# Hybrid decoder layer, head stage: decay projection, tanh and affine one job ahead, state copies one turn later

**Profiler page.** One profiled execution on the slowest core, in us unless ns is written; L12 is line 12 of the kernel. 1 busy time (PEld: TensorE's weight loads), 2 busy tenths in 40 slices (PEclk: granted clock), 3 DMA queues, 4 the chain that ended last, 5 costly groups with the idle time before them and its releaser, 6 DMA issues.

```text
span 1652.2 us, 26175 instructions; the slowest of 8 cores (1619.1 to 1652.2 us)
## 1 busy us (share of the span) xinstructions
PE 1245.0 (75%) x8799; PEld 676.9 (41%) x8920; DVE 688.4 (42%) x1473; ACT 620.0 (38%) x926; POOL 151.9 (9%) x140
## 2 busy tenths in 40 slices
PE   1565666666576666659999978549999999989994
PEld 0243434344353444224444434314444444444443
DVE  0564745546474746462222226752222222114445
ACT  4343434435353534223233355433323332343333
POOL 0010201010111201001221202220000000000000
PEclk9977888888788986779999988669999999999995
DMA  9824040422404052332122262342122211462212
GB/s 280 268 76 154 3 154 28 128 67 89 142 14 155 3 173 90 23 29 71 64 71 71 88 218 103 115 172 86 62 77 77 77 36 37 154 208 89 70 42 82
DMA packets 80225, 163.04 MB, mean 99 GB/s; under 512 B 19808, under 2 KB 42464, under 8 KB 70368
## 3 DMA queue, kind: packets, MB, share of 16 engines
q1 hardware_dynamic: 80096, 161.36, 30.6%
HBM read 134.09 MB, written 27.26 MB: 98 GB/s over the span
## 4 chain that ended last, share of the span: by engine, by line
PE 53%; DMA 14%; issue 11%; DVE 11%; ACT 9%; DVEq 1%; SPq 0%; POOL 0%; ACTq 0%; POOLq 0%
PE PS L337 39%; PE PS L565 8%; DMA arena<-wada 6%; DVE arena L755 5%; DVE arena L754 4%; ACT arena L587 4%; DMA nhs<-arena 2%; PE PS L461 2%; DMA arena<-spT 2%; DMA arena<-xT 1%; ACT arena L634 1%; DMA arena<-wd 1%; DMA arena<-win 1%; DVE arena L760 1%; PE PS L528 1%
## 5 line engine op out<-in xcount | busy, mean ns | idle before, releaser
L337 PE MATMUL PS<-arena 128*128 128x512 bf16 (+1 forms) x4219 | 871.5, 364 | 76.3 <-ACT arena L587 22.4
L337 PEld LDWEIGHTS PS<-arena 128*128 128x128 bf16 x4320 | 394.9, 102 | 494.7 <-issue 140.9
L754 DVE TENSOR_TENSOR arena<-arena,PS 128x512 bf16<-128x512 f32 (+3 forms) x230 | 174.7, 763 | 270.1 <-PE PS L337 247.8
L587 ACT ACTIVATE arena<-arena 128x2048 bf16<-128x2048 f32 (+2 forms) x100 | 177.9, 1783 | 125.5 <-DMA arena<-wada 84.1
L755 DVE SCALAR_TENSOR_TENSOR arena<-arena,PS 128x128 f32<-128x128 f32 (+1 forms) x336 | 137.0, 409 | 202.8 <-ACT arena L701 99.9
L565 PE MATMUL PS<-arena 128*128 128x512 bf16 (+1 forms) x860 | 173.7, 360 | 3.0 <-DVE arena L754 0.9
L755 DVE SCALAR_TENSOR_TENSOR arena<-PS,arena 128x512 f32<-128x512 f32 (+2 forms) x146 | 98.6, 686 | 181.1 <-PE PS L565 101.5
L742 ACT ACTIVATE arena<-PS 128x512 f32<-128x512 f32 (+1 forms) x110 | 58.5, 533 | 220.6 <-PE PS L337 220.6
L378 PE MATMUL PS<-arena 64*128 64x128 bf16 x256 | 15.9, 256 | 142.4 <-ACT arena L595 142.4
L565 PEld LDWEIGHTS PS<-arena 128*128 128x128 bf16 x880 | 80.8, 103 | 81.6 <-issue 7.6
L809 DVE TENSOR_TENSOR_SCAN arena<-arena 128x512 f32<-128x512 f32 (+1 forms) x40 | 42.5, 1063 | 140.0 <-ACT arena L638 139.9
(11 more groups left out here) (69 smaller groups left out, 817.2 us busy)
## 6 DMA issues: line engine op xcount, KB each, us to landing
arena<-wada SPq DMA_DIRECT2D x24, 1024.0 KB, 10.1
arena<-wgu SPq DMA_DIRECT2D x22, 1024.0 KB, 5.6
arena<-win SPq DMA_DIRECT2D x18, 1024.0 KB, 10.9
arena<-xT SPq DMA_DIRECT2D x8, 2048.0 KB, 16.1
arena<-wd SPq DMA_DIRECT2D x16, 704.0 KB, 4.4
nhs<-arena SPq DMA_DIRECT2D x8, 1024.0 KB, 5.5
arena<-wmb SPq DMA_DIRECT2D x8, 1024.0 KB, 4.9
x1s<-arena SPq DMA_DIRECT2D x4, 2048.0 KB, 8.0
```

The lines of the kernel that those rows point to most:

```text
L337: i = e.matmul(out, lhsT=wv[:, k, col:col + 128], rhs=act[:, k, c0:c0 + n], start=k == 0, stop=k == kc - 1)
L587: e.activation(out=wslot(w)[:, :nel], in_=STG[stg_slot[w]][:, :nel], func=AF.Copy).then_inc(s["cast"], 1)
L754: TT = lambda out, in0, in1, op: e.tensor_tensor(out=out, in0=in0, in1=in1, op=op)
```

**Old kernel.**

| what | value |
|---|---|
| median time of the runs | 1657.23 us |
| profiled execution: its time; span of its slowest core | 1653.8 us; 1652.2 us |
| head stage on the slowest core, first and last scan (L809) | 56.3 us and 636.5 us |
| 240 to 340 us: PE, DVE, ACT busy | 65.76, 58.81, 46.57 of 100 us |
| 240 to 340 us: granted TensorE clock | 0.86 |
| ACT L651 (g) waiting for PE, 60 to 640 us | 155.3 us in 39 waits |
| PE L378 (states) waiting for ACT L595 (`copy_kt`), 60 to 640 us | 142.4 us in 31 waits |
| DVE L809 (scan) waiting for ACT L638 (affine), 60 to 640 us | 129.8 us in 31 waits |
| ACT L587 (cast) waiting for the DMA from `wada`, 60 to 640 us | 73.5 us in 7 waits |
| eight matmuls of a g projection at 316.21 us and at 328.24 us | 1.90 us and 3.53 us |

**Reference program.**

```python
u = x * (1 + sc1) + sh1
z_q, z_f, z_i, z_og = columns of u @ w_in
q = silu(z_q)                                   # per head, 128 wide
f = lb + (1.0 - lb) * sigmoid(z_f)              # kernel: C0 + C1 * tanh(z_f / 2)
k, v = 1.0 - f, z_i
# chunkwise, exact per token:
b = cumsum(log(f))                              # kernel: running products of f (PP, RR)
qd, kt = q * exp(b), k * exp(b[-1] - b)
chunk_kv = einsum('bnshk,bnshv->bnhkv', kt, v)
s_next = exp(b[-1])[..., None] * s + chunk_kv   # state from chunk to chunk
o = tril(qd @ kd.T) @ v + qd @ s_starts
o = o * rsqrt(mean(o * o) + RMS_EPS) * hgrn_norm_w * silu(z_og)
```

**Modification.** PE projects f of job 0 ahead of the loop, and in turn `it` it projects q of job `it`, then does the scores of job `it-1`, and then projects f of job `it+1`. ACT follows: tanh and affine of job `it+1` stand behind the eviction of q and ahead of `copy_kt`. The state copies of job `it-2` open ACT's turn `it`; before, those of job `it-1` stood behind the eviction of v. The f projection waits for the q unit of the weights only, and the wait for the v unit moves to the g projection. On DVE `decay` and `mask` change places, and the first scan has one more wait (for the states of job `it-2`). The order of the PSUM ring follows the new order of the projections.

```diff
--- before.py
+++ after.py
@@ -252,10 +252,13 @@
         NRING = 3
         for i in range(8):
             ring("mod", i, "modt", i + 1)
+        ring("f", 0, "th", 1)
         for it in range(NJ + 9):
             if it < NJ:
-                ring("f", it, "th", it + 1)
                 ring("q", it, "qs", it + 1)
+            if it + 1 < NJ:
+                ring("f", it + 1, "th", it + 2)
+            if it < NJ:
                 ring("g", it, "sg", it + 1)
                 ring("v", it, "vt", it + 1)
             if 0 <= it - 2 < NJ:
@@ -432,26 +435,33 @@
             e.wait_ge(s["sct"], 1)
             for i in range(8):
                 mods(i)
+            def decay_in(i):
+                h, t = HJ[i]
+                c0, n = TILES[t]
+                bk = rbank("f", i)
+                unit_ready(UI[("q", h)])
+                if h == 0:
+                    e.wait_ge(s["u"], t + 1)
+                mm8(bk[:, :n], v3(wslot(UI[("q", h)]), 8), 128, UT, c0, n, s["pf"])
+
+            decay_in(0)
             for it in range(NJ + 9):
                 i = it
                 if i < NJ:
                     h, t = HJ[i]
                     c0, n = TILES[t]
-                    wq, wv_ = UI[("q", h)], UI[("v", h)]
-                    qf, vo = v3(wslot(wq), 8), v3(wslot(wv_), 8)
-                    if h == 0:
-                        e.wait_ge(s["u"], t + 1)
-                    bk = rbank("f", i)
-                    unit_ready(wv_)
-                    mm8(bk[:, :n], qf, 128, UT, c0, n, s["pf"])
+                    qf, vo = v3(wslot(UI[("q", h)]), 8), v3(wslot(UI[("v", h)]), 8)
+                    mm8(rbank("q", i)[:, :n], qf, 0, UT, c0, n, s["pq"])
                 if 0 <= it - 1 < NJ:
                     scores(it - 1)
-                if i < NJ:
-                    mm8(rbank("q", i)[:, :n], qf, 0, UT, c0, n, s["pq"])
+                if i + 1 < NJ:
+                    decay_in(i + 1)
                 if 0 <= it - 1 < NJ:
                     states(it - 1)
                 if i < NJ:
-                    mm8(rbank("g", i)[:, :n], vo, 128, UT, c0, n, s["pg"])
+                    bk = rbank("g", i)
+                    unit_ready(UI[("v", h)])
+                    mm8(bk[:, :n], vo, 128, UT, c0, n, s["pg"])
                 if 0 <= it - 2 < NJ:
                     outs(it - 2)
                 if i < NJ:
@@ -623,28 +633,37 @@
             cast_to(UI[("v", 0)])
             e.wait_ge(s["co"], 4)
             e.wait_ge(s["setup"], 5)
+            def decay_f(i):
+                h, t = HJ[i]
+                n = TILES[t][1]
+                e.wait_ge(s["pf"], i + 1)
+                if i >= 2:
+                    e.wait_ge(s["kt"], i - 1)
+                e.activation(out=FA[i % 2][:, :n], in_=PS[RI[("f", i)] % NRING][:, :n], func=AF.Tanh, scale=0.5).then_inc(s["th"], 1)
+                e.wait_ge(s["th"], i + 1)
+                if i >= 2:
+                    e.wait_ge(s["rr"], i - 1)
+                e.activation(out=FF[i % 2][:, :n], in_=FA[i % 2][:, :n], func=AF.Identity, scale=C1[:, h:h + 1], bias=C0[:, h:h + 1]).then_inc(s["fa"], 1)
+
+            decay_f(0)
             for it in range(NJ + 2):
                 i = it
+                if 0 <= it - 2 < NJ:
+                    state_copies(it - 2)
                 if i < NJ:
                     h, t = HJ[i]
                     n = TILES[t][1]
-                    e.wait_ge(s["pf"], i + 1)
-                    if i >= 2:
-                        e.wait_ge(s["kt"], i - 1)
-                    e.activation(out=FA[i % 2][:, :n], in_=PS[RI[("f", i)] % NRING][:, :n], func=AF.Tanh, scale=0.5).then_inc(s["th"], 1)
-                    e.wait_ge(s["th"], i + 1)
-                    if i >= 2:
-                        e.wait_ge(s["rr"], i - 1)
-                    e.activation(out=FF[i % 2][:, :n], in_=FA[i % 2][:, :n], func=AF.Identity, scale=C1[:, h:h + 1], bias=C0[:, h:h + 1]).then_inc(s["fa"], 1)
-                if 0 <= it - 1 < NJ:
-                    copy_kt(it - 1)
-                if i < NJ:
                     e.wait_ge(s["pq"], i + 1)
                     if i >= 2:
                         e.wait_ge(s["qd"], i - 1)
                         if isS[i - 2]:
                             e.wait_ge(s["qx"], HJ[i - 2][0] + 1)
                     e.activation(out=QS[i % 2][:, :n], in_=PS[RI[("q", i)] % NRING][:, :n], func=AF.Silu).then_inc(s["qs"], 1)
+                if i + 1 < NJ:
+                    decay_f(i + 1)
+                if 0 <= it - 1 < NJ:
+                    copy_kt(it - 1)
+                if i < NJ:
                     e.wait_ge(s["pg"], i + 1)
                     if i >= 3:
                         e.wait_ge(s["t1"], i - 2)
@@ -663,8 +682,6 @@
                         if h:
                             e.wait_ge(s["po"], 5 * h)
                         e.activation(out=S0B, in_=S0, func=AF.Copy).then_inc(s["s0b"], 1)
-                if 0 <= it - 1 < NJ:
-                    state_copies(it - 1)
                 if i < NJ and t < 4:
                     if t < 2:
                         cast_to(UI[("ada", 8 + 2 * h + t)])
@@ -804,8 +821,10 @@
                 nch = n // L
                 F, P = FF[i % 2], PP[i % 2]
                 e.wait_ge(s["fa"], i + 1)
-                if i >= 2 and isS[i - 2]:
-                    e.wait_ge(s["s0p"], HJ[i - 2][0] + 1)
+                if i >= 2:
+                    e.wait_ge(s["st"], ST0[i - 1])
+                    if isS[i - 2]:
+                        e.wait_ge(s["s0p"], HJ[i - 2][0] + 1)
                 e.tensor_tensor_scan(out=P[:, :n], data0=E[:, :n], data1=F[:, :n], initial=1.0, op0=ALU.max, op1=ALU.mult).then_inc(s["pp"], 1)
                 if i:
                     e.wait_ge(s["kt"], i)
@@ -918,10 +937,10 @@
             phase1(0)
             for it in range(NJ + 9):
                 i = it
+                if i < NJ:
+                    decay(i)
                 if 0 <= it - 1 < NJ:
                     mask(it - 1)
-                if i < NJ:
-                    decay(i)
                 if it < 4:
                     phase1(it + 1)
                 if 0 <= it - 1 < NJ:
```

**Outcome.** Change in run time: +1.9%.

The changed kernel is slower: the ratio to the kernel before is 1.0188, with a 95% interval of 1.0136 to 1.0240, so about 1688 us against 1657 us. Whether it is slower by more or by less than 2% this interval leaves open.

What follows compares the result with a forecast made beforehand. The prediction took a circle of waits among PE, ACT and the v eviction to bound the head stage, with no engine full. About 22 us over seven heads plus 12 us in the first gave +34 us, 1691 us, range 1655 to 1718.

Steps and rivals of the forecast that it cites:

- Direction and mechanism: Head stage: tanh, affine and key copy now wait for a projection PE does in the same turn; 0.4 to 2 us more a turn.
- the sum: Whole kernel: 12 us for the first head and about 22 us over seven heads, together +34 us, 1691 us.
- The first head: First head: key copy, states, g and v stand behind f's wait for DVE's input tile; 3 us a tile, 12 us.
- The other heads: Seven later heads: 0.4 to 2 us more a turn, counted as 3 us a head, about 22 us.
- the narrow tile's f: Later heads, turn with the narrow projection: gains perhaps 2 us.
- the circle: Head stage: v eviction, projection, tanh, affine, key copy, state matmuls, then g, outputs and v set the turns; no engine is full.
- The way to a faster kernel that the prediction named: Head stage: DVE circle binds more turns, some 24 wide turns lose 1.24 us or more; near 1625 us; faster by over 2%: 0.12.

**Why the prediction was right, and where its terms were off.**

The prediction was a slowdown to 1691 us, and the ratio of 1.0188 (1.0136 to 1.0240) puts the changed kernel at about 1688 us. It had given the largest chance, 0.52, to a slowdown of over 2%, and the interval does not decide that. The main cause is the place that the f projection of the next job was given, in the middle of PE's turn and, with its tanh and affine, ahead of the key copy. Moved to the end of the turn in all heads, with everything else of the change kept, the kernel took 1634.86 and 1632.47 us, against 1655.01 us of the kernel before on that chip; moved there in the first head alone, it came back from 1.0188 to 0.9996 of the time before.

**Direction and mechanism: right.** The prediction said that tanh, affine and key copy would now follow a projection that PE does in the same turn, instead of running beside ACT's copies and cast. In the trace after, ACT is free at 338.64 us, waits 1.03 us for f, and PE then idles 2.65 us for the key copy. The Trainium skill, "PSUM — Partial Sum Buffer", section "Engine vs sequencer instructions", says that ScalarE's queue is strict FIFO and that matmuls start and complete in program order; the trace agrees: in the first head, on one core, an f that waited 6.79 us started at 78.34 us, and the state matmuls and the g projection queued behind it at 84.36 and 84.90 us.

**That the sum came so close is luck in part.** It was made of 12 us for the first head and 22 us for the seven others, 34 us; in the traces the two are 22.8 and 13.1 us, 35.9 us. One term was too small by 10.8 us and the other too large by 8.9 us. The trace of the kernel before, on which both differences rest, may be some us quicker than its usual run.

**The first head: right mechanism, half the size.** The prediction counted 3 us a tile, 12 us in all, for the wait for DVE's input tile. The first head ends 22.8 us later than before (141.7 against 118.9 us). The mis-sized step was to take the wait that was already there as the measure. Before, on one core, PE did g and v of a job (3.7 us) while DVE made the next tile (4.45 us); after, that tile and f stand ahead of them. The first job alone ends 8.6 us later (68.9 against 60.3 us). On that core PE's waits for the three wide input tiles grew from 9.9 to 22.6 us, and a wait of 6.7 us for the narrow one was added. And behind a wait of 6.79 us f itself ran at a granted clock of 0.50 and took 3.57 us, where before, behind 3.52 us, it had run at 1.00.

**The other heads: 22 us predicted, 13.1 us measured.** The prediction added 0.4 to 2 us a wide turn and took off perhaps 2 us where the narrow tile's f is projected. A turn here is the time from one eviction of v to the next, in the mean of the cores and of heads 2 to 8. For the narrow tile's f the number came out: that turn, t=3, went from 12.8 to 10.8 us. But with the state copies moved alone, and no narrow f in it, it went to 10.5 us as well, so its gain does not show the reason that was given. The t=2 turn, from 10.6 to 13.3 us, was worse than the 2 us. Its way from the v eviction to the state matmuls grew by 1.4 us on average (5.30 to 6.73 us), a little less than was said, but the g behind them grew too, from 1.94 to 2.88 us on average. That is the clock: in one such turn, behind 2.65 us of idle PE, the granted clock was 0.52, the lower of its two levels (1.2 of 2.4 GHz), where it had been 1.00 in the stretch before, and g took 3.54 us. The Trainium skill, "TensorE: Matmul & The Clock Gate", section "What's actually happening", describes the same two levels, the lower one after idle time; the trace agrees in that turn, with 3.54 us against 1.90 us for the eight matmuls of a g in a t=2 turn before. The prediction named the clock only as something that could rise. All five turns together (-0.3, +1.0, +2.7, -2.0 and +0.4 us) make 1.9 us a head, where 3 were said. Why the t=0 and t=1 turns, which hold ACT's wait for the weights of `wada`, changed was not looked into.

**What the change took off the circle was worth more than was said.** The prediction saw that DVE's chain of scan, states and copies no longer holds up the tanh, but netted it inside each turn. Moving the state copies alone, without f a job ahead, made the kernel faster: 0.9840 of the time before (0.9821 to 0.9860), with the turn that had waited for DVE down from 12.8 to 10.5 us. So the change holds a gain of 1.6%, and against it f in mid-turn, with the rest of the change, costs 1.0188 / 0.984 = 1.035, 3.5%. Against the kernel with f at the end of the turn and all else kept it is 1.0188 / 0.987 = 1.032. By the traces the first is 26.9 us in the first head (141.7 - 114.8) and seven times 3.95 us in the others (75.51 - 71.56), 54.6 us in all, so about half of it lies in one head of eight.

**The way to a faster kernel that the prediction named** (DVE's chain binding more turns, and the kernel ending near 1625 us) did exist: with the state copies moved alone it took 1637.49 us against 1663.26 us on that chip. But f in mid-turn cost more than that.

What stays open: with the key copy put ahead of f, a head kept 2.5 us over the state copies alone (74.1 against 71.6 us), and its t=4 turn grew to 11.9 us. That the projection of the next head's wide tile ahead of a narrow g does this was only argued. Why the granted clock fell behind some idle times of PE and not behind others of the same length is open too.

**What to carry to other kernels.**

Work that is brought forward by a job has to go where its engine would idle or where another engine hides it, and not into the way from the latest arrival to the next consumer: the same projection, tanh and affine a job ahead cost some 3% in mid-turn, while at the turn's end the stage was over at 616.1 us, against 615.7 us with f not brought forward. Before a piece is put into an in-order queue ahead of others, look up the first turns of the pipeline, where its input comes late: putting f late in four turns of forty took the kernel from 1.0188 to 0.9996 of the time before. A change of several parts should be tried part by part; here one part gained 1.6% and the other hid it.

**What was not expected of the hardware.**

A short idle time of PE can be paid for twice. In one t=2 turn after the change, behind an idle time of 2.65 us, the eight matmuls of g took 3.54 us at a granted clock of 0.52; with the state copies moved alone, behind 1.00 and 0.85 us, they took 1.90 us. Over all t=2 turns of heads 2 to 8 on the 8 cores, the wait between the eviction of v and the states grew by 1.4 us, and the g behind it by another 0.9 us (1.94 to 2.88 us).

The length of the idle time alone does not decide it. Of those 56 g projections after the change, behind 2.67 us of idle on average, 11 took under 2.2 us and 12 over 3.3 us. In the t=3 turns, behind 2.35 us, 44 of 56 took under 2.2 us. And in the first head before the change, an f that had waited 3.52 us ran at a granted clock of 1.00.
